# PEER block on eight cores: the second gate's weights sent last and multiplied by TensorE, gathers and accumulator made plain

**Profile.** How to read it: one execution, slowest core, us unless ns; L and a number is a source line. 1 busy time by engine, 2 the same in 40 slices (tenths; PEclk the granted TensorE clock), 3 DMA queues, 4 the chain that set the end, 5 groups by cost and what they waited for, 6 DMA issues and landing times.

```text
span 388.9 us, 5093 instructions; the slowest of 8 cores (386.6 to 388.9 us)
## 1 busy us (share of the span) xinstructions
PE 256.0 (66%) x2001; PEld 166.6 (43%) x2001; DVE 220.2 (57%) x549; ACT 71.2 (18%) x180; POOL 102.7 (26%) x90
## 2 busy tenths in 40 slices
PE   2799789588899750887254652645634666666994
PEld 1576478355668740776122320322212222222762
DVE  0325558725730648195599549965479544544454
ACT  2324043022401020121422001200012000000103
POOL 0000003950010000024421642365421544443300
PEclk9879899899999885796865855666555755555799
DMA  7999999999999999999999999999999999999992
GB/s 188 324 336 340 345 341 339 345 314 333 343 343 339 344 347 342 339 324 330 344 340 347 339 329 350 341 312 355 334 332 339 346 330 342 337 318 337 342 321 84
DMA packets 18908, 127.13 MB, mean 327 GB/s; under 512 B 2370, under 2 KB 2882, under 8 KB 4548
## 3 DMA queue, kind: packets, MB, share of 16 engines
q0 software_dynamic: 9520, 67.11, 50.7%
q1 hardware_dynamic: 8784, 59.25, 45.3%
q10 hardware_dynamic: 580, 0.44, 0.4%
HBM read 126.53 MB, written 0.26 MB: 326 GB/s over the span
## 4 chain that ended last, share of the span: by engine, by line
DMA 52%; PE 20%; DVE 17%; issue 4%; SPq 3%; POOL 1%; ACT 1%; DVEq 0%
DMA ring<-in_experts,idx 25%; DMA ring<-in_ada_mix 8%; DMA ring<-in_ada_rows 8%; DMA ring<-in_experts,idx_last 6%; DMA ring<-in_w_out 5%; PE ps L1091 4%; PE ps L1275 4%; SPq L423 2%; PE ps L993 2%; DVE ring L933 2%; PE ps L1039 2%; DVE ring L703 2%; PE ps L1169 1%; POOL ring L483 1%; PE ps L1138 1%
## 5 line engine op out<-in xcount | busy, mean ns | idle before, releaser
L1275 PE MATMUL ps<-ring,diag 128*64 128x256 f32 x512 | 102.8, 553 | 83.0 <-DVE diag L941 82.7
L483 POOL DMA_INDIRECT ring<-in_experts,idx x62 | 73.9, 1192 | 162.8 <-PE ps L1275 88.7
L933 DVE SCALAR_TENSOR_TENSOR ring<-ring,hf_tok 128x1024 f32<-128x1024 f32 x64 | 78.2, 1223 | 65.2 <-DMA ring<-in_experts,idx 64.5
L1275 PEld LDWEIGHTS ps<-ring,diag 128*64 128x64 f32 x512 | 44.8, 190 | 137.6 <-DVE diag L941 114.6
L703 DVE SCALAR_TENSOR_TENSOR ring<-ring,silu_row 128x1024 f32<-128x1024 f32 x32 | 37.9, 1222 | 16.2 <-DMA ring<-in_ada_rows 16.2
L647 ACT ACTIVATE gel<-dot 128x1 f32<-128x1 f32 x64 | 13.0, 203 | 146.6 <-DVE ring L933 143.9
L1091 PE MATMUL ps<-ring,hfd 128*64 128x128 f32 x256 | 19.4, 321 | 8.0 <-DVE hfd L868 8.0
L1091 PEld LDWEIGHTS ps<-ring,hfd 128*64 128x64 f32 x256 | 18.3, 168 | 8.9 <-issue 8.7
L941 DVE TENSOR_SCALAR diag<-fold,gel,gate 128x64 f32<-128x64 f32 x64 | 21.4, 334 | 0.9 <-ACT gel L647 0.8
L1039 PE MATMUL ps<-w_kva,x_t 128*128 128x192 f32 x96 | 19.6, 359 | 1.5 <-DVE w_kva L722 1.3
L1039 PEld LDWEIGHTS ps<-w_kva,x_t 128*128 128x128 f32 x96 | 17.2, 208 | 4.3 <-DVE w_kva L722 2.4
(11 more groups left out here) (220 smaller groups left out, 327.1 us busy)
## 6 DMA issues: line engine op xcount, KB each, us to landing
ring<-in_ada_rows SPq DMA_DIRECT2D x16, 1024.0 KB, 28.3
ring<-in_ada_mix SPq DMA_DIRECT2D x8, 1024.0 KB, 21.0
ring<-in_w_gate SPq DMA_DIRECT2D x8, 1024.0 KB, 27.6
ring<-in_wq SPq DMA_DIRECT2D x8, 1024.0 KB, 26.0
ring<-in_w_poolx SPq DMA_DIRECT2D x4, 1024.0 KB, 22.9
ring<-in_w_out SPq DMA_DIRECT2D x4, 1024.0 KB, 19.8
x_t<-in_x_t SPq DMA_DIRECT2D x4, 768.0 KB, 19.6
ring<-in_uq SPq DMA_DIRECT2D x2, 768.0 KB, 32.1
```

The source lines that it names most:

```text
L483: g.indirect_dma_start(out=ring[at % RING][:, :], out_offset=None, in_=a["experts"], in_offset=bass.IndirectOffsetOnAxis(ap=idx[:, s:s + 1 ...
L933: v.scalar_tensor_tensor(out=u, in0=u, scalar=1.0, in1=hf_tok[:, :], op0=ALU.mult, op1=ALU.mult, accum_out=dot[:, s:s + 1]).then_inc(dot_r ...
L1275: ins = mm(ps[half * OWN:(half + 1) * OWN, 2 + side, 0:D // 4], diag[s % 4][:, :], rows[:, at:at + D // 4], start=(s == 0), stop=(s == SLO ...
```

**Timings so far.**

- median of 3 runs: 391.76 us (391.38 to 392.63)
- the profiled execution: its time, span of its slowest core: 390.68 us, 388.9 us
- spans of the cores: 386.6 to 388.9 us
- granted TensorE clock, mean by core: 0.756 to 0.779
- busy: PE, DVE, ACT, POOL: 66%, 57%, 18%, 26%
- bytes moved, mean rate: 127.13 MB, 327 GB/s
- gathers (queue q0), SyncE's queue (q1), share of 16 engines: 50.7%, 45.3%
- chain that ended last: DMA, PE, DVE: 52%, 20%, 17%

**Task.**

```python
mod = jax.nn.silu(c) @ w_ada + b_ada
sh_m, sc_m, gt_m, sh_f, sc_f, gt_f = jnp.split(mod[:, None, :], 6, axis=-1)
...
y = merge_branches(proj, attn, w_pool, pool_scale, w_out)   # attention and pooling, gated
x_mid = x + gt_m * rmsnorm(y, g_mix_post)
hf = modulate(rmsnorm(x_mid, g_ffn_pre), sh_f, sc_f)
x_new = x_mid + gt_f * rmsnorm(peer_ffn(hf, peer_wq, peer_keys, peer_u, peer_v), g_ffn_post)

def chunk(xc):                       # peer_ffn, per chunk of tokens
    q = (xc @ peer_wq).reshape(n_tok, PEER_HEADS, 2, PEER_HALF)
    s = jnp.einsum('thpc,pnc->thpn', q, peer_keys)
    s_top, i_top = lax.top_k(s, 16)
    ...                              # 16 best sums of the two halves: experts, softmax g
    u, v = peer_u[experts], peer_v[experts]
    a = jax.nn.gelu(jnp.einsum('thkd,td->thk', u, xc), approximate=False) * g
    return jnp.einsum('thk,thkd->td', a, v)
```

**Modification.** The four `ada_rows` chunks of the second gate leave the stream. Their 4 MB are laid out anew (`ada_gate`: three chunks of 1 MB with 256 features each; `ada_gate_end`: two pieces of 0.5 MB with 128 each) and are issued by SyncE once expert row SLOTS-4 has landed and their slots are free. TensorE multiplies them by silu(c), spread over 64 columns, into banks 0 and 1, on top of the bias. VectorE's `mod_rows` for this gate, the column of gains and its diagonal go. The last two expert slots are gathered whole like the others, instead of in halves and quarters; both halves of the features of a token add into one bank with 512-column products instead of two banks with 256; the filler products (WARM) go; `expert_weight(s)` follows `expert_dot(s + 1)` to the end.

```diff
 _ORDER = ("ada_mix*6 ada_rows ada_mix*2 ada_rows*2 w_lora ada_rows w_gate*2 uq*2 w_gate uk w_gate ada_rows w_gate*2 ada_rows "
-          "w_gate*2 ada_rows w_poolx*4 uv w_pool ada_rows w_out*2 ada_rows w_out*2 ada_rows*3 wq*8 "
-          "ada_rows*4")
...
-AT_ONCE = SLOTS - 6
-LAST = 2
-WARM = {s: 4 for s in range(SLOTS - 9, SLOTS - 4)} | {SLOTS - 4: 3, SLOTS - 3: 3}
+BEHIND = SLOTS - 4
+GATES = 3
+ENDS = 2
+GATE_W = 2 * P
+END_W = GATE_W // ENDS
+FRONT = D // 2 - END_W // 2
...
+            sp.wait_ge(rows_in[BEHIND % RING], 16 * (BEHIND // RING + 1))
+            for n in range(GATES):
+                wait_free(sp, NCH + SLOTS + n)
+                sp.dma_start(ring[(NCH + SLOTS + n) % RING][:, :], a["ada_gate"][n]).then_inc(gate_in[n], 16)
+            wait_free(sp, NCH + SLOTS + GATES)
+            for n in range(ENDS):
+                w = slice(n * KC * END_W, (n + 1) * KC * END_W)
+                sp.dma_start(ring[(NCH + SLOTS + GATES) % RING][:, w], a["ada_gate_end"][n]).then_inc(gate_in[GATES + n], 16)
+            for n, w in ((0, slice(0, FRONT)), (1, slice(FRONT, D // 2))):
                 sp.wait_ge(out_ready, n + 1)
...
                 if s == SLOTS // 2:
-                    pool.wait_ge(gcol_ready, 1)
-                    g.tensor_tensor(gcol_diag[:, :, :], ident[:, :].unsqueeze(1).to_broadcast([P, KC, P]),
-                                    gcol_ffn[:, :].unsqueeze(2).to_broadcast([P, KC, P]), ALU.mult).then_inc(gdiag_ready, 1)
+                    g.tensor_copy(silu_gate[:, :, :], silu[:, :, 0:1].to_broadcast([P, KC, OWN])).then_inc(silu_gate_ready, 1)
                 if s % 8 == 0:
                     pool.wait_ge(idx_ready, s // 8 + 1)
                 wait_free(pool, at)
-                if s >= SLOTS - LAST:
-                    continue
                 g.indirect_dma_start(out=ring[at % RING][:, :], out_offset=None, in_=a["experts"],
                                      in_offset=bass.IndirectOffsetOnAxis(ap=idx[:, s:s + 1], axis=0),
                                      ).then_inc(rows_in[s % RING], 16)
-
-            halves = a["experts"].rearrange("e (t d) -> (e t) d", t=2)
-            pool.wait_ge(idx_last_ready, 2 * LAST)
-            for l in range(LAST):
-                s = SLOTS - LAST + l
-                g.indirect_dma_start(out=ring[(NCH + s) % RING][:, 0:D], out_offset=None, in_=halves,
-                                     in_offset=bass.IndirectOffsetOnAxis(ap=idx_last[l][0][:, :], axis=0),
-                                     ).then_inc(rows_in[s % RING], 16)
...
-                                     ).then_inc(v_side_in[side], 16)
...
+            act.dma_start(late_rows[0:2, :], a["late_rows"]).then_inc(late_in, 16)
...
-            for side, done, n in ((0, acc_left, 1), (1, v_used, SLOTS)):
-                act.wait_ge(done, n)
-                w = slice(side * D // 4, (side + 1) * D // 4)
-                f(y_sq.rearrange("p k t -> p (k t)")[:, w], bank(2 + side, D // 4), ACT.Square,
-                  accum_out=o_ss[:, side:side + 1]).then_inc(o_sq_ready, 1)
+            act.wait_ge(v_used, SLOTS)
+            f(y_sq.rearrange("p k t -> p (k t)"), bank(2), ACT.Square, accum_out=o_ss[:, :]).then_inc(o_sq_ready, 1)
...
                     route(hg)
                     if hg == 0:
-                        for i in range(12, 16):
-                            mod_rows(i)
-                        gt_f = mod_vector(3)
-                        v.tensor_tensor(gcol_ffn[:, :], gt_f, colv("g_ffn_post"), ALU.mult).then_inc(gcol_ready, 1)
                         dve.wait_ge(hf_tok_ready, 1)
                     gate_norm(hg)
-                    if hg == HG - 1:
-
-                        dve.wait_ge(idx_ready, 2 * HG)
...
-                        for side in range(2):
-                            v.tensor_scalar(idx_side[side][:, :], idx[:, SLOTS - 1:SLOTS], 4.0, 2.0 + side, ALU.mult,
-                                            ALU.add).then_inc(idx_side_ready, 1)
                 expert_dot(s)
-                if 0 < s <= AT_ONCE:
+                if s:
                     expert_weight(s - 1)
-                if AT_ONCE <= s < SLOTS - LAST:
-                    expert_weight(s)
-            for s in range(SLOTS - LAST, SLOTS):
-                expert_weight(s)
+            expert_weight(SLOTS - 1)
...
             dve.wait_ge(final_rows_ready, 2)
-            for side in range(2):
-                dve.wait_ge(o_sq_ready, side + 1)
-                w = slice(side * D // 4, (side + 1) * D // 4)
-                step.add(v.tensor_tensor(gcol_row[:, w], bank(2 + side, D // 4), gcol_row[:, w], ALU.mult))
             dve.wait_ge(o_std_ready, 1)
             step.link(v.reciprocal(o_rs[:, :], o_std[:, :]))
-            for n in range(2):
-                w = slice(n * D // 4, (n + 1) * D // 4)
-                v.scalar_tensor_tensor(out=x_mid_tok[:, w], in0=gcol_row[:, w], scalar=o_rs[:, :], in1=x_mid_tok[:, w],
-                                       op0=ALU.mult, op1=ALU.add).then_inc(out_ready, 1)
+            step.link(v.scalar_tensor_tensor(out=gain_row[:, :], in0=bank(2), scalar=o_rs[:, :], in1=gain_row[:, :],
+                                             op0=ALU.mult, op1=ALU.mult))
+            for bank_n, done, w in ((0, GATES + 1, slice(0, FRONT)), (1, GATES + ENDS, slice(FRONT, D // 2))):
+                dve.wait_ge(gate_rows_done, done)
+                step.link(v.tensor_tensor(gain_row[:, w], bank(bank_n, w.stop - w.start), gain_row[:, w], ALU.mult))
+                v.tensor_tensor(x_mid_tok[:, w], gain_row[:, w], x_mid_tok[:, w], ALU.add).then_inc(out_ready, 1)
...
+            def gate_rows(n):
+                pe.wait_ge(gate_in[n], 16)
+                place = ring[(NCH + SLOTS + min(n, GATES)) % RING]
+                end = n - GATES
+                bank_n, at, width = (0, n * P, P) if end < 0 else ((0, GATES * P, END_W // 2), (1, 0, END_W // 2))[end]
+                first = max(end, 0) * KC * END_W
+                w = place[:, first:first + KC * 2 * width].rearrange("p (k h f) -> p k h f", k=KC, h=2)
+                for k in range(KC):
+                    for half in range(2):
+                        ins = mm(ps[half * OWN:(half + 1) * OWN, bank_n, at:at + width], silu_gate[:, k, :], w[:, k, half, :],
+                                 start=False, stop=(k == KC - 1), skip_group_check=True, tile_position=(0, half * OWN))
+                ins.then_inc(gate_rows_done, 1)
             for s in range(SLOTS):
                 pe.wait_ge(diag_ready, s + 1)
-                if SLOTS - LAST <= s < SLOTS - 1:
-                    pe.wait_ge(v_last_in[s - SLOTS + LAST], 16)
                 rows = ring[(NCH + s) % RING][:, D:2 * D]
-                for side in range(2):
-                    if s == SLOTS - 1:
-                        pe.wait_ge(v_side_in[side], 16)
-                    for half in range(2):
-                        at = side * D // 2 + half * D // 4
-                        ins = mm(ps[half * OWN:(half + 1) * OWN, 2 + side, 0:D // 4], diag[s % 4][:, :], rows[:, at:at + D // 4],
-                                 start=(s == 0), stop=(s == SLOTS - 1), tile_position=(0, half * OWN))
-                    if s == SLOTS - 1 and side == 0:
-                        ins.then_inc(acc_left, 1)
+                for half in range(2):
+                    ins = mm(ps[half * OWN:(half + 1) * OWN, 2, :], diag[s % 4][:, :], rows[:, half * D // 2:(half + 1) * D // 2],
+                             start=(s == 0), stop=(s == SLOTS - 1), tile_position=(0, half * OWN))
                 ins.then_inc(v_used, 1)
-                for _ in range(WARM.get(s, 0)):
-                    mm(bank(7, P), ones[:, :], ident[:, :], start=True, stop=True)
                 if s == SLOTS - 10:
-                    pe.wait_ge(gdiag_ready, 1)
+                    pe.wait_ge(late_in, 16)
+                    pe.wait_ge(silu_gate_ready, 1)
                     for k in range(KC):
                         half, at = k // 4, (k % 4) * P
                         mm(ps[half * OWN:(half + 1) * OWN, 4, at:at + P], x_mid[:, k, :], ident[:, :], start=True, stop=True,
                            tile_position=(0, half * OWN))
-                        ins = mm(ps[half * OWN:(half + 1) * OWN, 5, at:at + P], ones[:, 0:OWN], gcol_diag[:, k, :],
-                                 start=True, stop=True, tile_position=(0, half * OWN))
-                    ins.then_inc(final_rows_done, 1)
+                    mm(bank(0, FRONT), late_rows[0:2, 0:P], late_rows[0:2, P + D // 2:P + D // 2 + FRONT], start=True, stop=False,
+                       skip_group_check=True)
+                    mm(bank(1, D // 2 - FRONT), late_rows[0:2, 0:P], late_rows[0:2, P + D // 2 + FRONT:P + D], start=True,
+                       stop=False, skip_group_check=True)
+                    mm(bank(5), late_rows[0:2, 0:P], late_rows[0:2, P:P + D // 2], start=True,
+                       stop=True).then_inc(final_rows_done, 1)
```

(65 more changed lines are left out.)

**Forecast.** Transfers were taken to bound the kernel almost throughout. 391.8 us plus 4 for idle DMA engines before the first gathers plus 0 for an unchanged tail gave 395.8, stated as 395.5 us, range 391.5 to 400 us.

**After the run.** The edit cost 3.1% of the run time.

The changed kernel takes 404.43 us (median of 9 runs) against 391.79 us before (10 runs): ratio 1.0311, 95% interval 1.0289 to 1.0332. Measured again later, it took 401.24 us (4 runs) beside 391.54 us, ratio 1.0266 (1.0239 to 1.0293). The profiled execution took 402.64 us; its slowest core spans 400.9 us, 12.0 us more than the 388.9 us before.

The account below looks back on a forecast made before the run.

Parts of the forecast that it names:

- The kernel is bound by its transfers and no later stage returns an idle time: Whole kernel: DMA engines busy 0.93 to 1.00 around the routing; lost transfer time stays lost, as the experts' stage is transfer bound.
- A hole of 3 to 6 us, I take 4: Between the last wq chunk (169 to 171 us) and first gathered rows (173.5 or later): DMA engines run dry, likeliest 4 us.
- They hang on a chain from the last w_out chunk: First indices, releasing the first gather at 171.59 us, follow w_out's last chunk (136.9) through TensorE, ScalarE and VectorE; time unchanged.
- a tail like today's: Kernel's end: 7 to 10 us behind the last bytes, likeliest 8, against 8 us today from VectorE's last awaited landing, 380.84.
- plus 0: Closing's term in the sum: the time behind the last bytes stays about 8 us, so it adds 0 us.
- Two queues share the engines: Closing transfers: expert rows and gate pieces share the DMA engines, as ada_rows chunks came 6.5 us apart once gathers ran beside them.
- the last row lands 3 to 5 us before the last gate piece: Closing: the last expert row was to land some 3 to 5 us ahead of the gate's final piece.

**Why the prediction failed: right cause, hole read from one core.**

The main cause of the 12 us (403.9 us against 391.8) is a hole in the transfers. The four 1 MB chunks of the gate's weights used to keep the DMA engines busy while the first expert indices were being made. With them gone, the engines thinned out from 165 us on the slowest core, were empty from 170 us and moved the first gathered bytes at 178.2 us: 10.8 us of engine time lost. Sent at the end, the 4 MB cost 9.8 us (405.75 us with the gate in both places, 395.93 us with it in the old place only); taken out of the old place, they saved only 1.9 us (405.75 to 403.87 us) or, against the second measurement of the changed kernel, 4.5 us.

- **The kernel is bound by its transfers and no later stage returns an idle time: held.** The engines were busy for 0.99 of 200 to 370 us in both kernels. With the gate sent in both places, 12.4 us of extra transfer brought the time from between 401.2 and 403.9 us to 405.8 us only; with no gate transfer at all the kernel was 5.4 us faster and not 12.4 than with it in the old place (390.5 against 395.9 us); with the first indices delayed by 5.05 us it took 6.2 us more (407.4 against 401.2 us).
- **"A hole of 3 to 6 us, I take 4": this is the step that failed.** The slowest core had 10.8 us, the luckiest 4.8 to 5.2 us. The prediction took the hole as the time from the landing of the last `wq` chunk, 169 to 171 us, to the first gathered bytes, from 173.5 us. The landing was right: 169.6 us on the slowest core. Two other things were off. It took the first gather (issued at 171.59 us) from the page's one core, which had the earliest of all eight; others went up to 175.11 us even before the change, and on the slowest core after it data moved only from 178.2 us, 4.7 us later than 173.5. And it took the engines as full until the last landing: they were busy for only 0.48 of 165 to 170 us, which cost 2.6 us of engine time.
- **"They hang on a chain from the last w_out chunk": true of the page's core only.** On the late cores that chunk had landed before it was wanted, and the chain ran through TensorE's earlier work (core 1 before the change, core 0 after it). The change had no part in that, and the mean time of the first gather hardly moved (172.6 us before, 173.1 us after); the scatter was there already.
- **The slowest core counts, and its lead was hidden before.** While filler chunks lay in the queue, a core whose indices came 3.5 us late lost nothing: before, spans were 2.3 us apart. Without them every late microsecond is on the path, and the spans were 6.3 us apart, nearly in the order of the first gathers, 394.6 to 400.9 us. The prediction had no term for this.
- **The closing, "a tail like today's", plus 0: 8.6 us behind the last bytes lay within its 7 to 10, but the 0 was wrong.** The 8 us of the kernel before were counted from the last row that VectorE waited for; parts of that row landed until 383.3 us, 5.6 us before the end. And the end hung on TensorE's queue behind the last expert row, not on the gate's last bytes. The simpler closing alone, without filler products and with whole last rows, costs 4.9 us (395.9 us with the gate in its old place, against 391.0); sent behind the experts, the gate's bytes hide 2.6 us of it (they cost 9.8 us and not 12.4). So 2.3 us net stand where the sum had nothing. Making the last six weights at once, so that a gate piece runs before the last dot, took 2.3 us from that closing.
- **Two queues share the engines: held; the last row lands 3 to 5 us before the last gate piece: too low.** It was 7.0 us (385.35 and 392.3), with the last rows awaited 5.0 and 6.4 us apart instead of about 3. The Trainium skill, "DMA: Bandwidth & Descriptors", section "Queues, rings and completion order", says that each engine goes round its queues packet by packet; the landings agree.
- **The range, 391.5 to 400 us, missed by the hole alone.** With 10.8 us in place of 4 the prediction's own sum (391.8 + 4 + 0 = 395.8 us, stated as 395.5) gives 402.6 us, outside the range. The 1.3 us up to 403.9 us have to come from the closing. In the second measurement the slowest core's hole was 8.4 us, and the time 401.2 us.

What stays open: what makes some cores late. The first gather's time scatters by 2 to 5 us over the cores and from one execution to the next. On the slowest core of the changed kernel and the one with the earliest gather, 4.0 of 4.9 us are there when the output projection's result is copied (141.96 and 137.95 us), so the source lies upstream of the change. From 110 to 130 us the slowest core was granted 0.83 to 0.84 of TensorE's full clock and the core with the earliest gather 0.89 to 1.00, but another core was as late (first gather at 174.92 us) at 1.00; no run changed anything there. The difference between the two measurements of the changed kernel goes with the latest first gathers, 175.2 and 173.2 us in the two profiles.

**What to carry to other kernels.**

Where transfers bound a kernel, bytes are not free to move: a transfer that doesn't depend on a computed index is the filler for the time in which the indices are made, and moved to another place it is paid twice, once as a hole and once as bytes. Before taking it away, read on every core when the last independent transfer lands and when the first dependent one moves its first byte; the difference on the latest core is most of the price (8.6 of 10.8 us here), and it grows with the scatter that the filler hid. The rest is the thinning out before the last landing, which only the busy share of the engines shows. And compare two closings from the same event: the last row waited for is not the last byte.

**What the runs showed of the hardware.**

- **A core moved more while its neighbours were idle.** Around 340 GB/s is the rate of a core with its engines at a share of 0.99 while all eight move. From 174 to 176 us only cores 2, 5 and 6 of the changed kernel moved anything; core 2, whose gathers began 4.3 us before those of core 0, moved 396 GB/s at a share of 0.98 from 175 to 178 us, while core 0 moved nothing, and 414 GB/s at 1.05 from 178 to 180. The busy share alone doesn't show this: it read the same at 338 and at 396 GB/s. This points to a limit of the steady stage that lies behind the engines; no run tested it. The Trainium skill, "DMA: Bandwidth & Descriptors", section "Specifications", names about 358 GB/s as a core's part of the memory and 435 GB/s as the ceiling of the way into SBUF; the rows on both sides of 358 agree with a memory limit that is shared.
- **From the issue of the first gather to moving bytes it took 1.7 and 3.0 us** (170.89 to 172.6 on core 2, 175.21 to 178.2 on core 0), which adds to the hole of every core.
- **The engines thin out before the last landing.** With nothing queued behind the last 1 MB chunk (issued at 142.0 us, landed 27.6 us later) their share was 1.00 from 160 to 165 us and 0.48 from 165 to 170 us.
- **TensorE's clock in the closing.** 512-column products took 1.97 us for four records at a granted clock of 0.50 and 1.02 us at 1.00, the levels of 1.2 and 2.4 GHz. With the filler products removed, the last five slices are granted 0.5, 0.8, 0.5, 0.5 and 0.9, where they were 0.5, 0.5, 0.7, 0.9 and 0.9; 32 records of gate products had run for a good 2 us before the next product was at the short time.
